# Turning normalised heads and spectra channel-first by DMA between SBUF buffers in place of TensorE

### What is the reference?

```
proj = einsum('bsd,de->bse', rmsnorm(h, norm1_g), w_in)      # q | k | v | f
q, k = axial_rope(rmsnorm(q, ...)), axial_rope(rmsnorm(k, ...))
a_out = rmsnorm(attention_group(q, k, v), attn_out_g)         # 8 heads of 128, GQA over 2 kv heads
f_out = rmsnorm(fourier_group(f, w_fmix), fourier_out_g)      # Re(2-D DFT), then a linear map per group
mix = concatenate([a_out, f_out], axis=-1)                    # (B, S, 2048)
h = h + einsum('bse,ed->bsd', mix, w_out)
...                                                           # gated conv MLP, final norm
```

### What does the change do?

Eight of the sixteen turnings, the four `at` and the first four `ot`, leave TensorE and PSUM. SyncE issues a transposing DMA for each, from the bf16 tile `a_tm` or `f_n[0]` (256 KB) into one of two new SBUF buffers `turned`; the third and later ones wait until VectorE has read the buffer two before. They stand in the SyncE queue behind `residual(0)` to `residual(5)` and ahead of the other ten residual loads. VectorE's multiplication by the gain keeps its place in the order of steps, waits for the DMA, and reads the SBUF buffer. The eight turnings after the attention remain on TensorE. The weight loads that reuse the buffers' space wait for the last reading.

```
-                elif kind == "at":
-                    if item[2] == 0:
-                        e.wait_ge(s_atm, item[1] + 1)
-                    turn_part(a_tm[item[1]], user, item[2])
-                elif kind == "ot":
-                    if item[2] == 0:
-                        e.wait_ge(s_fn, item[1] + 1)
-                    turn_part(f_n[0], user, item[2])
...
+        turned = [at(R_SLOT + 16896 + i * 2048, 2048, BF16, "p (h t) -> p h t", t=128) for i in range(2)]
...
+                if kind in ("at", "ot"):                      # VectorE
+                    n = item[1] + (4 if kind == "ot" else 0)
+                    if item[2] == 0:
+                        return
+                    if n == 0:
+                        e.wait_ge(d_gain, 32)
+                    e.wait_ge(d_td[n % 2], 16 * (n // 2 + 1))
+                    if kind == "at":
+                        turned_heads(turned[n % 2], item[1] * 128, s_td)
+                    else:
+                        turned_spectrum(turned[n % 2], OT[item[1]], s_td)
+                    return
...
             e.wait_ge(s_om, 4)                                # GpSimd
+            e.wait_ge(s_td, 8)
             weights(slots[0], wout_d[:, 2 * 8192:3 * 8192], d_wo2)
...
             for dc in range(6):                               # SyncE
                 residual(dc)
-            e.wait_ge(s_fn, 4)
+
+            def turn(n):
+
+                e.wait_ge(s_atm if n < 4 else s_fn, n % 4 + 1)
+                if n >= 2:
+                    e.wait_ge(s_td, n - 1)
+                e.dma_start_transpose(out=turned[n % 2], in_=a_tm[n] if n < 4 else f_n[0]).then_inc(d_td[n % 2], 16)
+
+            for n in range(8):
+                turn(n)
             e.wait_ge(s_pv, 32)
             for dc in range(6, 16):
                 residual(dc)
```

More of the change, by code:

```diff
@@ L116, in _fill_plan @@
             kind = item[0]
-            if kind == "nop":
+            if kind in ("nop", "at", "ot"):
                 continue
-            begins = {"z": item[-1] == 0, "at": item[-1] == 0, "ot": item[-1] == 0, "oe": item[-1] % 2 == 0,
+            begins = {"z": item[-1] == 0, "oe": item[-1] % 2 == 0,
                       "hs": item[-1] == 0, "hp": item[-1] == 0, "ht": True, "hf": item[-1] == 0, "hss": True}[kind]
@@ L541, in build_program @@
         d_y = [sem(f"d_y{i}") for i in range(4)]
+        d_td = [sem(f"d_td{i}") for i in range(2)]
         s_xst, s_tile, s_trn, s_ab = (sem(n_) for n_ in ("s_xst", "s_tile", "s_trn", "s_ab"))
@@ L561, in build_program @@
         s_ts, s_u2s, s_ws, s_quad = (sem(n_) for n_ in ("s_ts", "s_u2s", "s_ws", "s_quad"))
-        s_tv, s_tp = sem("s_tv"), sem("s_tp")
+        s_tv, s_tp, s_td = sem("s_tv"), sem("s_tp"), sem("s_td")
         s_rpm = sem("s_rpm")
@@ L907, in _ @@
             e.wait_ge(d_wo0, 16)
-            e.wait_ge(s_zD, fill_freed_dve(("ot", 0, 0)))
+            e.wait_ge(s_td, 5)
             first_block(4)
@@ L911, in _ @@
             out_tile(5, 4)
-            e.wait_ge(s_zD, fill_freed_dve(("ot", 1, 0)))
+            e.wait_ge(s_td, 6)
             first_block(5)
@@ L916, in _ @@
             e.wait_ge(s_wh, 1)
-            e.wait_ge(s_zD, fill_freed_dve(("ot", 2, 0)))
+            e.wait_ge(s_td, 7)
             first_block(6)
@@ L1519, in _, with turned_heads @@
                     fold(i // 2)
-            def turned_heads(pv, col0):
+            def turned_heads(pv, col0, done):
                 for p0, n, m0, st in own_map(col0):
@@ L1527, in turned_heads, with turned_spectrum @@
                     m = e.tensor_tensor(md, pv[:, :, p0:p0 + n], gaT.unsqueeze(2).to_broadcast([128, 8, n]), ALU.mult)
-                m.then_inc(s_zD, 1)
-            def turned_spectrum(pv, t):
+                m.then_inc(done, 1)
+            def turned_spectrum(pv, t, done):
                 c0 = 1 + t * 128
                 md = mixT[:, 8:16, c0:c0 + 128] if t >= 4 else mixT[:, 8:16, c0 + 127:c0 - 1:-1]
-                e.tensor_tensor(md, pv, gfT.unsqueeze(2).to_broadcast([128, 8, 128]), ALU.mult).then_inc(s_zD, 1)
+                e.tensor_tensor(md, pv, gfT.unsqueeze(2).to_broadcast([128, 8, 128]), ALU.mult).then_inc(done, 1)
             def fill(item):
@@ L1539, in fill @@
                     return
+                if kind in ("at", "ot"):
[10 more added lines that the diff above has]
+                    return
                 user = FILL_USER[item]
                 b = FILL_USERS[user][1]
-                pv8 = ps_bf(b).rearrange("p (h t) -> p h t", t=128)
                 if kind == "z":
@@ L1547, in fill @@
                         e.tensor_copy(ZT[:, a, g, par:2 * NF:2], ps(b, NF)).then_inc(s_zD, 1)
[L1548 to L1555, removed]
                 elif kind == "oe" and item[2] % 2 == 1:
@@ L1648, in last_heads @@
                 e.wait_ge(s_z, user + 1)
-                turned_heads(ps_bf(FILL_USERS[user][1]).rearrange("p (h t) -> p h t", t=128), 512 + tl * 128)
+                turned_heads(ps_bf(FILL_USERS[user][1]).rearrange("p (h t) -> p h t", t=128), 512 + tl * 128, s_zD)
             def last_spectrum(i):
@@ L1653, in last_spectrum @@
                 e.wait_ge(s_z, user + 1)
-                turned_spectrum(ps_bf(FILL_USERS[user][1]).rearrange("p (h t) -> p h t", t=128), OT[i])
+                turned_spectrum(ps_bf(FILL_USERS[user][1]).rearrange("p (h t) -> p h t", t=128), OT[i], s_zD)
             attention_norm(1)
```

### What did one profiled run look like?

The page is one execution under the profiler, slowest core; times in us unless marked ns, Lnnn a source line. Parts: engine busy times, 40 slices in busy tenths (PEclk is TensorE's granted clock), DMA queues, the critical chain, the costliest instruction groups (busy, mean ns, idle before and its releaser), DMA issues.

```text
span 1446.2 us, 29175 instructions; the slowest of 8 cores (1439.9 to 1446.2 us)
## 1 busy us (share of the span) xinstructions
PE 1386.8 (96%) x10883; PEld 950.7 (66%) x10883; DVE 1007.6 (70%) x1655; ACT 531.0 (37%) x977; POOL 99.9 (7%) x149
## 2 busy tenths in 40 slices
PE   4799999999999999999999999999999999999996
PEld 2344444577669667877777777777777777777745
DVE  2258377644655558688988877777787777777777
ACT  3357451489882322232232222222222222222244
POOL 1212120000000000000000000000000000000000
PEclk9999999999999999999999999999999999999999
DMA  8986314202308601444444443344444334453436
GB/s 212 184 188 204 76 34 97 53 8 62 87 4 209 112 1 30 74 83 86 74 81 88 88 85 72 75 79 88 89 88 87 73 72 77 88 102 67 76 76 222
DMA packets 45485, 132.00 MB, mean 91 GB/s; under 512 B 4641, under 2 KB 13858, under 8 KB 45218
## 3 DMA queue, kind: packets, MB, share of 16 engines
q0 software_dynamic: 25200, 90.45, 34.9%
q1 hardware_dynamic: 19858, 38.63, 8.5%
q10 hardware_dynamic: 288, 1.05, 0.2%
HBM read 212.16 MB, written 8.39 MB: 153 GB/s over the span
## 4 chain that ended last, share of the span: by engine, by line
PE 82%; DVE 7%; DMA 6%; issue 3%; ACT 2%; POOL 0%; DVEq 0%; SPq 0%; ACTq 0%; POOLq 0%
PE psum L1025 33%; PE psum L1041 17%; PE psum L641 8%; PE psum L971 5%; PE psum L728 4%; PE psum L708 3%; PE psum L1017 3%; DMA arena<-xT_own 3%; PE psum L1092 3%; PE psum L897 2%; DMA arena<-rope 1%; DMA arena<-win 1%; PE psum L766 1%; DVE arena L1696 1%; PE psum L600 1%
## 5 line engine op out<-in xcount | busy, mean ns | idle before, releaser
L1025 PE MATMUL psum<-arena 128*128 128x258 bf16 x4480 | 526.6, 273 | 6.2 <-DVE arena L1825 5.5
L1025 PEld LDWEIGHTS psum<-arena 128*128 128x128 bf16 x4480 | 435.6, 97 | 105.6 <-issue 10.4
L1041 PE MATMUL psum<-arena 128*128 128x512 bf16 x1152 | 274.5, 379 | 0.0
L1346 ACT ACTIVATE arena<-arena 128x512 f32<-128x512 f32 x120 | 98.0, 817 | 424.6 <-DVE arena L1833 205.4
L641 PE MATMUL psum<-arena 128*128 128x512 bf16 (+1 forms) x864 | 192.5, 379 | 0.5 <-DMA arena<-win 0.5
L1041 PEld LDWEIGHTS psum<-arena 128*128 128x128 bf16 x1152 | 112.2, 97 | 103.0
L641 PEld LDWEIGHTS psum<-arena 128*128 128x128 bf16 (+1 forms) x864 | 81.8, 97 | 94.0 <-issue 0.9
L1278 ACT ACTIVATE arena<-psum 128x1024 bf16<-128x1024 f32 x128 | 129.4, 1024 | 20.8 <-PE psum L708 14.8
L1782 DVE TENSOR_TENSOR arena<-psum,arena 128x512 f32<-128x512 f32 x160 | 109.7, 686 | 18.9 <-PE psum L1041 18.9
L1765 DVE SCALAR_TENSOR_TENSOR arena<-arena 128x512 f32<-128x512 f32 x120 | 89.5, 746 | 36.8 <-ACT arena L1346 36.8
L1351 ACT ACTIVATE arena<-arena 128x512 f32<-128x512 f32 x88 | 54.9, 624 | 121.1 <-DVE arena L1768 121.1
(11 more groups left out here) (167 smaller groups left out, 1440.8 us busy)
## 6 DMA issues: line engine op xcount, KB each, us to landing
arena<-wup POOLq DMA_DIRECT2D x44, 1024.0 KB, 8.6
arena<-wdn POOLq DMA_DIRECT2D x32, 512.0 KB, 9.8
arena<-xT_nat SPq DMA_DIRECT2D x16, 513.0 KB, 9.7
arena<-win POOLq DMA_DIRECT2D x4, 2048.0 KB, 21.8
arena<-xT_oth SPq DMA_DIRECT2D x16, 512.0 KB, 5.0
arena<-wout POOLq DMA_DIRECT2D x4, 2048.0 KB, 21.6
arena<-xT_own SPq DMA_DIRECT2D x14, 513.0 KB, 9.6
arena<-rope SPq DMA_DIRECT2D x34, 128.0 KB, 4.3
```

What stands on the lines that cost most here:

```text
L1025: m = e.matmul(group(g)[:, h, :], weights[:, k, :], tokens[:, k, 256 * h:256 * h + 258], start=first and k == 0, stop=last and k == 7, ski ...
L1041: m = e.matmul(ps(6 + n % 2), w[:, j, c0:c0 + 128], actT[:, act_slot(cbase + j), t0:t0 + 512], start=j == 0, stop=j == nch - 1)
L1346: e.activation(quad_dst(quad), quad_src(c, quad)[:, :, 1:257], AF.Identity, bias=cb[:, ch:ch + 1], scale=cw[:, 3 * ch + 1:3 * ch + 2]).the ...
```

### How long did it take before?

| what | value |
|---|---|
| profiled execution, its own time | 1447.69 us |
| its span, slowest of 8 cores | 1446.2 us |
| TensorE matmul busy | 1386.8 us, 96% of the span |
| VectorE busy | 1007.6 us, 70% |
| ScalarE busy | 531.0 us, 37% |
| DMA from issue to landing, 128 KB (`rope`, SyncE queue) | 4.3 us |
| DMA from issue to landing, 512 KB (`xT_oth`, SyncE queue) | 5.0 us |
| DMA from issue to landing, 513 KB (`xT_nat`, the residual) | 9.7 us |

### What was expected?

The prediction took TensorE and ScalarE as nearly full, with VectorE tied to TensorE once per head. It summed 1448.3 + 16 (head tiles) + 2 (Fourier tiles) - 3 (TensorE time saved) to about 1463 us, 8 times in 10 between 1447 and 1505 us.

### What happened to the run time?

Change in run time: +0.96%.

The changed kernel took 1462.84 us, the median of 4 runs (1462.22 to 1463.27), against 1448.64 us before (1447.51 to 1450.64, 4 runs). The ratio is 1.0096, with a 95% interval of 1.0079 to 1.0114: slower by 14.2 us.

The account below looks back on a forecast made before the run.

Parts of the forecast that it names:

- The place of the loss: First head tile, turned by DMA behind six residual loads and the weight block: needed at 363.68 us, lands at 374 or later.
- The way from VectorE to TensorE: Fourth head tile ready between 382 and 395 us, next head's evacuation 10 to 23 us late, TensorE standing with it.
- The time of one transposing transfer: Each DMA turning of a head tile was estimated at 5 to 10 us, four taking two or three such latencies.
- Four Fourier tiles, 2 us: The four Fourier turnings have three or more steps of slack and cost perhaps 2 us in all.
- TensorE time saved, 3 us: 64 of 128 transposes leave TensorE, about half of 10.7 us; ScalarE's exponentials let only 3 us show.
- 16 us for the head tiles: Term added for the head evacuation on VectorE coming 10 to 23 us late and TensorE standing with it.
- The strongest way to the other side: Transposing transfers skip the loads' queue, land in under 4 us, no head waits: about 1445 us; faster by over 0.2%: 0.10.

### Why was the prediction right?

**The main cause.** The kernel became 14.2 us slower (1462.84 against 1448.64 us) because the first of the four head tiles, turned by DMA, landed 17.8 us after its issue on the slowest core, at 378.0 us, right behind six residual loads and a weight block that filled the 16 DMA engines and landed by 377.0 us. VectorE, which works in a fixed order, waited 14.60 us for it, the evacuation of the next head came 14.0 us late (counted from the writing of the head tiles), and TensorE, which needs that head's PSUM banks, stood 16.45 us. With all these loads moved behind the turnings of the heads, the first one landed after 3.4 us, VectorE's wait for it was 0.21 us, and the kernel took 1.0001 times the time of before (0.9980 to 1.0022).

**The place of the loss: right.** The prediction read from the DMA share (over 1 up to 372 us) that the first tile, needed at 363.68 us, could not land before 374 us. It was used at 378.01 us; the loads ended a little later than was read, at 377.0 us (at 376.0 us in the kernel before). Turning only the Fourier tiles by DMA, and the heads on TensorE, left no loss (0.9983, 0.9958 to 1.0009), so nothing of it lies elsewhere.

**The way from VectorE to TensorE: right.** The prediction had the evacuation 10 to 23 us late, with the fourth tile ready between 382 and 395 us, and TensorE standing with it. The evacuation was 14.0 us late, and the fourth tile was multiplied at 385.02 us. The bounds themselves do not follow quite from the figures given for them: after 374 us, one to three transfers of 5 to 10 us end between 379 and 404 us.

**The time of one transposing transfer: too long.** It was put at 5 to 10 us. Where no load was in flight it was 2.7 to 4.7 us for 256 KB on the slowest core, so most of the loss is not transposing but standing behind other transfers. The Trainium skill, "VectorE: DVE Perf Modes", "The three transpose paths", gives 1309 ns for 128x128 by DMA; eight of these one after the other would be 10.5 us, an estimate from that page. The measurement decides: 128x1024 landed in 2.7 us at best, so that figure does not simply add up over a larger transfer.

**Four Fourier tiles, 2 us: too much.** They were to cost 2 us by their waits. VectorE did wait up to 3.01 us for one of them, but no loss shows: with the Fourier tiles alone by DMA the time from the first set of four head tiles to the second fell from about 75.88 to 74.74 us on every core.

**TensorE time saved, 3 us: too much.** In the changed kernel about 0.5 us came back after the head tiles; with the Fourier tiles alone by DMA it was 1.15 us. What the heads' transposes free on TensorE only brought it earlier to the stop: it got there 2.3 us sooner, and stood 16.45 us for an evacuation that came 14.0 us late.

**The clock: not in the sum.** While TensorE stood, the granted clock fell from 1.00 to 0.50, and eight value products took 1.19 us in place of 0.61 us after it. The lateness grew from 14.0 to 15.9 us by the next head, so the clock and the restart cost about 1.9 us. With all loads moved away TensorE still stood 2.9 to 3.5 us on each core; the two cores whose clock stayed at 1.00 lost nothing, and the six where it fell to 0.50 lost 0.9 to 2.3 us. That the sum of 1463 us came so near to 1462.84 us is thus partly luck. It had 16 us for the head tiles (14.0 measured), 2 us for the Fourier waits (none), 3 us saved (about 0.5) and nothing for the clock (about 1.9): 15 us against 15.4 us on the slowest core, from terms that were off by about 2 us each.

**The strongest way to the other side: fell.** It said that transfers which did not queue and landed in under 4 us would leave no wait, and a time of about 1445 us. With the loads away the first transfer did land in 3.4 us, and the kernel was still no faster: TensorE stood 3.38 us ahead of the next head, since the fourth tile was issued only when the second had left its buffer, and landed 4.4 us after that, over the 4 us of the condition. More buffers, or a later place for the multiplications in VectorE's order, were not tried.

### What carries over to other kernels?

Before a transposition or copy between on-chip buffers is handed to DMA, look at what the DMA engines carry at that time, in every queue, and count the wait from the end of those loads, not from the length of the transfer. Where the data of those loads is needed much later, move them: here the kernel with the loads behind the turnings took again the time of before. Give to DMA those tiles whose consumer has several steps of slack (here the Fourier tiles, for about 1 us of the 76 us between the two sets of head tiles), and leave on TensorE those that a fixed-order engine needs right away.

### What was not expected of the hardware?

A transposing DMA of 256 KB holds SyncE's queue 1.23 us when the engines are free, but the first one here held it 12.0 us and the second 4.5 us, so a blocked transfer also delays the issue of the ones behind it.

A weight block in flight on GpSimd's queue alone stretched the first transposing transfer on SyncE's from 3.4 to 8.0 us, and the residual loads alone, ahead in its own queue, to 5.5 us, but both together to 15.9 us (all on core 5): more than the two delays added (4.6 and 2.1 us on top of 3.4). The traces show why: the groups of loads slow each other down. The weight block alone had landed at 364.3 us and the residual loads alone at 360.9 us, but together they took until 374.6 us, and each time the turning landed 0.8 to 1.8 us behind the last of them (366.1, 361.7 and 375.6 us). The Trainium skill, "DMA: Bandwidth & Descriptors", "Rules for kernel authors", says that DMAs issued from different engines run on the same 16 DMA engines and interleave. The 8.0 us agree with it.
